# Two more down projections as seven products of halves, beside the scan

## The edit

The down products of the runs (0, 0, 0) and (0, 1, 1) join `HALVED_DOWN`. Their sums of the hidden activations are made in stages of their own (`hidsum`), none before the stage `gmlp` of the scan beside them. One of the four sums is written over the half of `hid` that it is made from, and the other three go to the places of `uv`, `ex7` and `part_sums`. The order of the first two sums changes for all halved down runs.

```diff
--- before.py
+++ after.py
@@ -50,7 +50,8 @@
 
 HALVED = {(0, 0, 1): range(1, 11), (1, 0, 0): range(1, 11), (1, 0, 1): range(2, 11)}
 HALVED_Z = {(0, 1): (0, 1, 2, 3, 4, 5, 8, 9), (0, 0): (0, 1, 2, 3, 4, 5, 8, 9)}
-HALVED_DOWN = [(1, 0, 0), (1, 0, 1)]
+HALVED_DOWN = [(0, 0, 0), (0, 1, 1), (1, 0, 0), (1, 0, 1)]
+BESIDE_SCAN = [(0, 0, 0), (0, 1, 1)]
 LENT = 4
 
 
@@ -222,6 +223,24 @@
                 out.append(("inv", stage[2]))
             ready.discard(stage[2])
         out.append(stage)
+    return out
+
+
+def with_hidden(plan):
+
+    out, ready, waiting = [], set(), {run: [] for run in BESIDE_SCAN}
+    for stage in plan:
+        out.append(stage)
+        run = None
+        if stage[0] == "gmlp" and stage[1] == 0:
+            run = (0, 0, 0) if stage[2] else (0, 1, 1)
+            ready.add(run)
+        elif stage[0] == "up" and stage[1:4] in waiting:
+            run = stage[1:4]
+            waiting[run].append(("hidsum", *stage[1:]))
+        if run in ready and run in waiting:
+            out += waiting[run]
+            waiting[run] = []
     return out
 
 
@@ -339,7 +358,7 @@
     for p in range(4):
         plan += [("down", *run, p, i) for i in range(len(DOWN_K))] + [("square", 0, p, "h"), ("gsquare", p)]
     plan += [("xsum",), ("xnorm",)]
-    return with_halves(with_inverses(plan)) + second_order()
+    return with_halves(with_hidden(with_inverses(plan))) + second_order()
 
 
 def second_order():
@@ -405,7 +424,7 @@
                 self.last_halved[run_of(stage)] = self.slab[n]
                 if sums_follow(stage):
                     self.summed_at[n] = len(self.summed_at)
-                    self.set_of[n] = int(kind == "up") if kind in ("gate", "up") else self.summed_at[n] % 2
+                    self.set_of[n] = int(kind == "up") if kind in ("gate", "up") else 1 if stage[1:4] in BESIDE_SCAN else self.summed_at[n] % 2
                     self.set_free[n], self.set_read[n] = set_freed[self.set_of[n]], set_read[self.set_of[n]]
             if kind == "halves":
                 self.halves_at[stage[2]] = len(self.halves_at)
@@ -516,6 +535,8 @@
             elif kind == "vada":
                 if stage[3] == 0:
                     self.ada_slab[stage[1:3]] = len(self.ada_slab)
+            elif kind == "hidsum":
+                self.count_hid(stage)
             elif kind == "vsum":
                 self.a += 1
                 self.ada_at[stage[1:]] = self.a
@@ -536,7 +557,7 @@
 
     def count_hid(self, up):
 
-        if up[1:4] in HALVED_DOWN:
+        if up[1:4] in HALVED_DOWN and (up[0] == "hidsum" or up[1:4] not in BESIDE_SCAN):
             self.hid_halves[up[1:]] = len(self.hid_halves) + 1
 
 
@@ -856,8 +877,15 @@
         halves = [shaped(work[:, uv_at + i * 4 * P:uv_at + i * 4 * P + 4 * P], 4, P) for i in range(4)]
         z_halves = [shaped(ex7[:, 2 * i:2 * i + 2, :].rearrange("p a b -> p (a b)"), 4, P) for i in range(4)]
         hid_of = hid.rearrange("p (k e) c -> p k e c", e=2)
-        hid_sums = [shaped(work[:, lf_at + i * KF // 2 * P:lf_at + (i + 1) * KF // 2 * P], KF // 2, P) for i in range(4)]
+        hid_sums = [[work[:, lf_at + (i * KF // 2 + k) * P:lf_at + (i * KF // 2 + k + 1) * P] for k in range(KF // 2)] for i in range(4)]
         assert lf_at + 2 * KF * P <= uv_at
+        left = [shaped(work[:, uv_at:uv_at + KD * L], 2 * KD, P)[:, k, :] for k in range(2 * KD)]
+        left += [ex7[:, k // 2, k % 2 * P:k % 2 * P + P] for k in range(16)] + [part_sums[:, 0, 0, :]]
+        in_place = [[hid[:, 2 * k, P:2 * P] for k in range(KF // 2)], *(left[i * KF // 2:(i + 1) * KF // 2] for i in range(3))]
+
+        def hid_sums_of(run):
+
+            return in_place if run in BESIDE_SCAN else hid_sums
 
         def ring_place(k):
 
@@ -1324,7 +1352,7 @@
                             up = ("up", *stage[1:4], ks.stop - 1)
                             pe.wait_ge(ev_d, at.up_at[up[1:]])
                             pe.wait_ge(hid_halved, at.hid_halves[up[1:]])
-                            s1, s2, s3, s4 = (one[:, ks, :] for one in hid_sums)
+                            s1, s2, s3, s4 = (one[ks] for one in hid_sums_of(stage[1:4]))
                             (a11, a12), (a21, a22) = ([hid_of[:, ks, e, t * P:t * P + P] for e in range(2)] for t in range(2))
                         else:
                             h_ready(KD - 1)
@@ -1336,7 +1364,7 @@
 
                             many = weight.shape[1]
                             for k in range(many):
-                                one, other = weight[:, k, :], act[:, k, :]
+                                one, other = weight[:, k, :], act[k] if type(act) is list else act[:, k, :]
                                 last = nc.tensor.matmul(ps[:, b, place * P:place * P + P], *((other, one) if tokens_first else (one, other)),
                                                         start=(k == 0 and (first or kind != "down")),
                                                         stop=(k == many - 1 and sums_follow(stage)), skip_group_check=True)
@@ -2068,16 +2096,14 @@
                     if up[1:] not in at.hid_halves:
                         return
                     p, run = up[4], up[1:4]
-                    s1, s2, s3, s4 = (one[:, p, :] for one in hid_sums)
+                    s1, s2, s3, s4 = (one[p] for one in hid_sums_of(run))
                     (a11, a12), (a21, a22) = ([hid[:, 2 * p + e, t * P:t * P + P] for e in range(2)] for t in range(2))
                     if p == 0 and HALVED_DOWN.index(run):
                         before = HALVED_DOWN[HALVED_DOWN.index(run) - 1]
                         dve.wait_ge(fb_slab, at.last_halved["down", *before] + 1)
                     dve.wait_ge(ev_d, at.up_at[up[1:]])
-                    tt(s1, a21, a22, add).then_inc(dve_own, 1)
-                    first = S.next(dve_own)
-                    tt(s3, a21, a11, sub)
-                    dve.wait_ge(dve_own, first)
+                    own(tt(s3, a21, a11, sub))
+                    own(tt(s1, a21, a22, add))
                     own(tt(s2, s1, a11, sub))
                     tt(s4, a12, s2, sub).then_inc(hid_halved, 1)
 
@@ -2217,6 +2243,8 @@
                                 last = stt(xs[s][:, 2 * p + c, :], sil[:, which, c * L:c * L + L],
                                            mod[:, l, (2, 8)[j] * KD + 2 * p + c, s:s + 1], xs[s][:, 2 * p + c, :], mul, add)
                             last.then_inc(ev_d, 1)
+                    elif kind == "hidsum":
+                        halve_hid(("up", *stage[1:]))
                     elif kind == "up":
                         b = done()
                         l, s, j, p = stage[1:]
@@ -2224,7 +2252,8 @@
                         dve.wait_ge(ev_a, copied)
                         tt(hid[:, 2 * p:2 * p + 2, :], sil[:, nth % 2, :].rearrange("p (c n) -> p c n", c=2),
                            ps[:, b, :].rearrange("p (c n) -> p c n", c=2), mul).then_inc(ev_d, 1)
-                        halve_hid(stage)
+                        if stage[1:4] not in BESIDE_SCAN:
+                            halve_hid(stage)
                     elif kind == "down" and stage[5] == len(DOWN_K) - 1:
                         b = done()
                         l, s, j, p = stage[1:5]
```

## The computation

```python
def _swiglu(h, w1, w3, w2):          # h 256x1024, w1 and w3 1024x2816, w2 2816x1024
    return (jax.nn.silu(h @ w1) * (h @ w3)) @ w2

for l in range(DEPTH):
    lat = lat + 0.5 * ml[2] * _swiglu(_modulate(lat, ...), *ffn1)      # run (l, 0, 0)
    cx = cx + 0.5 * mc[2] * _swiglu(_modulate(cx, ...), *ffn1)         # run (l, 1, 0)
    out_cx, s_f, s_b = _token_mixer(h_cx, ...)                         # scan (l, 1)
    out_lat, _, _ = _token_mixer(_modulate(lat, ...), ..., s_f, s_b)   # scan (l, 0)
    lat = lat + 0.5 * ml[8] * _swiglu(_modulate(lat, ...), *ffn2)      # run (l, 0, 1)
    if not last:
        cx = cx + 0.5 * mc[8] * _swiglu(_modulate(cx, ...), *ffn2)     # run (l, 1, 1)
```

## The kernel as it stood

| what | us |
|---|---|
| median of three runs | 2989.33 |
| lowest and highest | 2986.47, 2992.79 |
| the profiled execution's own time | 2988.4 |
| its span in the profile | 2986.5 |
| TensorE matmuls busy (PE) | 2817.0 (94%) |
| VectorE busy (DVE) | 1155.4 (39%) |
| ScalarE busy (ACT) | 556.1 (19%) |
| GpSimd busy (POOL) | 621.8 (21%) |

### One profiled run, no edit

One profiled execution on the slowest core, in us unless ns is written; L12 is line 12 of the kernel. 1 busy time (PEld: TensorE's weight loads), 2 busy tenths in 40 slices (PEclk: granted clock), 3 DMA queues, 4 the chain that ended last, 5 costly groups with the idle time before them and its releaser, 6 DMA issues.

```text
span 2986.5 us, 42182 instructions
## 1 busy us (share of the span) xinstructions
PE 2817.0 (94%) x18274; PEld 2423.2 (81%) x18274; DVE 1155.4 (39%) x2204; ACT 556.1 (19%) x856; POOL 621.8 (21%) x584
## 2 busy tenths in 40 slices
PE   8999999999999999999999999999999999866766
PEld 6888988889888899899988888889988888533433
DVE  3865235452433334745214344435355312210111
ACT  2101222124211101010033116210012330100000
POOL 0001411122121075068601210038800000000000
PEclk9999999999999999999999999999999999988878
DMA  9764543344443556764544444365433328899998
GB/s 406 297 263 163 175 150 134 121 141 171 140 141 127 196 199 229 272 219 166 183 147 143 139 153 143 130 224 170 165 135 130 105 91 351 381 432 430 430 430 371
DMA packets 74155, 641.62 MB, mean 215 GB/s; under 512 B 8304, under 2 KB 9584, under 8 KB 17648
## 3 DMA queue, kind: packets, MB, share of 16 engines
q1 hardware_dynamic: 71376, 631.55, 56.5%
q10 hardware_dynamic: 2592, 7.33, 0.6%
HBM read 637.80 MB, written 1.05 MB: 214 GB/s over the span
## 4 chain that ended last, share of the span: by engine, by line
PE 86%; DMA 12%; DVE 1%; issue 0%; ACT 0%; POOL 0%; SPq 0%; DVEq 0%; POOLq 0%; ACTq 0%
PE ps L1364 27%; PE ps L1340 20%; PE ps L1386 13%; DMA work<-in_w_moe 11%; PE ps L1561 7%; PE ps L1397 3%; PE ps L1591 2%; PE ps L1374 2%; PE ps L1145 2%; PE ps L1450 1%; PE ps L1167 1%; PE ps L1568 1%; PE ps L1272 1%; PE ps L1536 0%; PE ps L1539 0%; DMA ring<-in_w 0%
## 5 line engine op out<-in xcount | busy, mean ns | idle before, releaser
L2760 POOL TENSOR_TENSOR ring<-ring 128x512 f32<-128x512 f32 (+1 forms) x294 | 374.2, 1301 | 783.0 <-DMA ring<-in_w 315.7
L1364 PE MATMUL ps<-ring 128*128 128x256 f32 x2368 | 517.4, 380 | 0.6 <-ACT ring L1784 0.6
L1364 PEld LDWEIGHTS ps<-ring 128*128 128x128 f32 x2368 | 447.3, 190 | 63.2 <-issue 2.4
L2029 DVE TENSOR_TENSOR work<-work,ps 128x128 f32<-128x128 f32 (+3 forms) x534 | 185.6, 386 | 714.6 <-PE ps L1340 349.2
L1340 PE MATMUL ps<-work,ring 128*128 128x128 f32 x3312 | 385.8, 275 | 0.3 <-POOL work L2760 0.3
L1386 PE MATMUL ps<-work,ring 128*128 128x256 f32 x1760 | 385.5, 380 | 0.0
L1340 PEld LDWEIGHTS ps<-work,ring 128*128 128x128 f32 x3312 | 377.6, 192 | 0.5 <-POOL work L2760 0.5
L1386 PEld LDWEIGHTS ps<-work,ring 128*128 128x128 f32 x1760 | 332.5, 190 | 46.2 <-issue 2.1
L1364 PE MATMUL ps<-h,ring 128*128 128x256 f32 x1408 | 310.7, 382 | 6.5 <-ACT h L1784 2.9
L1364 PEld LDWEIGHTS ps<-h,ring 128*128 128x128 f32 x1408 | 265.8, 191 | 47.0 <-issue 5.7
L2029 DVE TENSOR_TENSOR work<-work 128x128 f32<-128x128 f32 (+4 forms) x566 | 261.6, 511 | 52.1 <-ACT eb L1812 24.9
(11 more groups left out here) (315 smaller groups left out, 2655.6 us busy)
## 6 DMA issues: line engine op xcount, KB each, us to landing
ring<-in_w SPq DMA_DIRECT2D x210, 1024.0 KB, 4.9
work<-in_w_moe SPq DMA_DIRECT2D x22, 4096.0 KB, 33.5
ring<-in_w_moe SPq DMA_DIRECT2D x22, 4096.0 KB, 33.4
ring<-in_w_in SPq DMA_DIRECT2D x80, 1024.0 KB, 4.9
work<-in_w_ada SPq DMA_DIRECT2D x40, 1024.0 KB, 6.1
ring<-in_w_ada SPq DMA_DIRECT2D x32, 1024.0 KB, 5.1
ring<-in_w SPq DMA_DIRECT2D x28, 768.0 KB, 4.2
ring<-in_w_out SPq DMA_DIRECT2D x16, 1024.0 KB, 5.1
```

Source lines behind the costliest of these rows:

```text
L1364: last = nc.tensor.matmul(ps[:, b, c * L:c * L + L], w[:, k * L + c * P:k * L + c * P + P], hs[cols][:, k, :], start=(k == 0), stop=(k == ...
L2029: return nc.vector.tensor_tensor(o, i0, i1, op)
L2760: return nc.gpsimd.tensor_tensor(o, i0, i1, ALU.subtract)
```

## Forecast, written ahead of the run

TensorE was taken to bound the kernel where the change acts. From 2989.3 us, minus 16 saved, plus waits of 9.6 and 7.6, came about 2990; it predicted 2989 us, 8 in 10 between 2978 and 2998.

## On the chip

The kernel now needs 0.61% more time.

| what | before | after |
|---|---|---|
| median, us | 2988.68 (4 runs) | 3006.92 (4 runs) |
| lowest to highest, us | 2986.47 to 2992.79 | 3005.24 to 3008.49 |
| span in the profile, us | 2986.5 | 3006.7 |
| PE busy, us | 2817.0 | 2808.9 |
| DVE busy, us | 1155.4 | 1220.0 |

The ratio is 1.0061, with a 95% interval of 1.0049 to 1.0073: the change costs 18 us. Lines after L57 are shifted in the kernel after: the plain down product is L1414 and the halved one L1368, the weights' differences are L2789, GpSimd's product of decays and keys is L2817 and L2819, and VectorE's `tensor_tensor` is L2057.

The account below looks back on a forecast made before the run.

Parts of the forecast that it names:

- TensorE bounds the kernel there, and both runs save 16 us: Both layer-0 down runs: TensorE busy throughout; a plain run takes 75.0 us, as halves 67.0 us; two runs save 16 us.
- GpSimd works in program order: GpSimd, both down runs: the product of decays and keys holds up subtractions that TensorE wants, sixth slab first, fourth slab second.
- The other side: GpSimd in both down runs: it fits the product in with little wait; ends near 2978 us; chance of faster 0.25.
- GpSimd takes the product up at about 568 us; TensorE waits 9.6 and 7.6 us: First run: product ends 577.6, subtractions 581.6, wanted about 572; second: subtractions end 942.4, wanted 934.8.
- The waits cost what they last: TensorE in both down runs: the sum added just the waits, 9.6 and 7.6 us, with no term for the clock.
- The sums of the hidden halves, the write in place and the lent slot are off the path: VectorE in both runs: sums and write in place cost about 12 us a run, off the path; the ring lends a slot.
- The rival to the slower side: VectorE, sums ahead of decays: 4 us further behind each run, waits grow equally; ends at 2998 us; chance of slower 0.25.

## Looking back

### Why the prediction missed

The measured outcome, 18 us slower, has one main cause: the subtractions added to GpSimd do not fit there beside the scan's last product of decays and keys (fifteen instructions, 9.5 us). TensorE waits 26.1 us for GpSimd and loses another 5.7 us at the lower clock behind the waits, where the multiplication as seven products of halves saves 14.4. The prediction had 17.2 us of the waits. What it lacked of them, 8.9 us, comes from VectorE: the same subtractions slow it to 40% of its speed just where the scan needs it, so that GpSimd gets its product late. With the subtractions cut to next to nothing (16 columns each, so that the output is no longer right) and the last head's product moved from GpSimd to VectorE, the kernel took 2975.9 us, 12 us less than before and 31 us less than with the full change.

The waits and the clock account for every kernel that was run. Waits are TensorE's two, for GpSimd's differences or for the scan's keys. The mark is TensorE's first matmul behind the second down run; the clock is what the matmuls behind the two waits took beyond their time at full clock; what is left of the mark is the same within 0.5 us (us; all but the median are of the profiled execution):

| what was changed in the kernel after | median | mark | waits | clock | left |
|---|---|---|---|---|---|
| nothing | 3006.9 | 1016.9 | 26.1 | 5.7 | 985.1 |
| last head's product moved to VectorE | 3007.5 | 1015.7 | 27.5 | 3.3 | 984.9 |
| differences of three slabs narrow | 2996.0 | 1004.4 | 15.5 | 3.9 | 985.0 |
| both of these | 2996.5 | 1006.8 | 15.9 | 5.6 | 985.3 |
| awaited differences ahead of the product | 2996.1 | 1006.2 | 17.4 | 4.0 | 984.8 |
| all differences narrow | 2989.9 | 997.8 | 8.3 | 4.5 | 985.0 |
| all narrow, and product moved | 2975.9 | 985.3 | 0.4 | 0.0 | 984.9 |

In the kernel before, the mark is at 998.7, 13.7 us above the 985.0: the 14.4 that are saved, less a new wait of 1.1 that every changed kernel has.

- *TensorE bounds the kernel there, and both runs save 16 us.* Right, but a little large. The timeline gives 6.26 us for a halved slab of 8 blocks and 4.68 for one of 6, against 6.91 (32 records of a plain one, 545.55 to 552.46) and 5.18 (the same at 24 records): 8 x 0.65 + 4 x 0.50 = 7.2 us a run, 14.4 in all. The count of records in a window of 10 us takes in some that are cut by its edges, and for short records that share is larger.
- *GpSimd works in program order, so the product of decays and keys delays the differences behind it, at the sixth slab of the first run and the fourth of the second.* Right in place and mechanism: both waits are there, and nowhere else. With those differences set ahead of the product, TensorE waited 17.4 us for the scan's keys instead, and the kernel took 2996.1 us. The other side, that GpSimd fits the product in with little wait and the kernel ends near 2978, did not come.
- *GpSimd takes the product up at about 568 us; TensorE waits 9.6 and 7.6 us.* This is the step that failed. The product began at 572.9 us, and the waits were 15.7 and 10.4 us: 8.9 us more. The prediction took VectorE's decays (the small instructions that make the exponents which GpSimd's product waits for) at the speed that they had with GpSimd idle. Beside GpSimd's subtractions, fifteen `tensor_tensor` of 128x128 took 707 ns each instead of 280, and a decay 12.2 us instead of 4.5 (551.5 to 563.7, against 553.4 to 557.9). In the second run twelve of them took 5.74 us instead of 2.51. With the differences of only three slabs cut to 16 columns the fifteen were at 285 ns again, the waits 8.2 and 7.3 us, and the kernel took 2996.0 us. That the first of these is so near the predicted 9.6 is in part luck: the product then began at 565.2 and not at 568, and TensorE wanted the differences at 570.5 and not at 572.
- *The waits cost what they last.* The second step that failed: the sum put the clock behind a wait at nothing, without a reason. TensorE's granted clock fell to 1.2 GHz in both waits and stayed there for some 5 us of work behind each. Against the same records at full clock that is 2.7 us in the first run (4.21 for 2.17, 1.45 for 0.83) and 3.0 in the second (5.49 for 2.84, 1.39 for 1.06).
- *The sums of the hidden halves, the write in place and the lent slot are off the path.* Borne out, taken together: the run with GpSimd all but idle had them all and was 12 us faster than before. Not all of it was off the way to the product, though: in the second run the last of the hidden sums stand ahead of the first decay, which begins 1.0 us behind the start of the down run instead of 0.3.
- *The rival to the slower side* was that VectorE falls 4 us behind in each run, to 2998 us. Its direction was right, and so nearly was its size, 8 us of longer waits where 8.9 came; its reason was not. In the first run the sums ahead of the second decay added 2.4 - 0.9 = 1.5 us, GpSimd's subtractions 7.7 us, by which the product began later (572.87) than with the three slabs narrow (565.21). The time still came out 9 us above 2998, for the clock and the smaller saving.

The sum by what the traces show: - 14.4 + 26.1 + 5.7 + 1.1 (the new wait of TensorE, at the first slab of the output projection, 634.85 us, whose releaser the profile does not show) = 18.5 us at the end of the second run, where the timeline has 1016.86 against 998.66, 18.2 us later. The spans, of one execution each, differ by 20.2 and the medians by 18.2; where the 2 us behind 1017 us come from stays open.

VectorE's loss fits what the Trainium skill says on its page "SBUF — State Buffer", section "Who interferes with whom": a VectorE instruction with two inputs in SBUF contends with a GpSimd instruction that reads SBUF, and one with at most one such input does not, unless it runs in a two-port mode, which a copy can enter. The trace agrees. In the second gate and up stretch of the kernel after (VectorE, 907.8 to 912.9 us), GpSimd's subtractions run from 907.85 to 911.7; the row with one input in PSUM, at 910.08, is at its usual 687 ns. The four with both in SBUF, from 910.80 on, take 479 ns on average, against 292 for the same four with GpSimd idle (926.9 to 928.3 us): one took 1.04 us, the others 0.29, as GpSimd had stopped by then:

```profile
L2057 DVE TENSOR_TENSOR work<-work 128x128 f32<-128x128 f32 x4 | 1.9, 479 | 0.1
L2057 DVE TENSOR_TENSOR work<-work,ps 128x512 f32<-128x512 f32 x1 | 0.7, 687 | 3.7 <-PE ps L1392 3.7
```

The fall of the clock fits the Trainium skill's page "TensorE: Matmul & The Clock Gate", section "What's actually happening", by which the throttled state is the default and activity releases it: the granted clock was 0.50 in the waits and 1.00 again some 5 us after work resumed.

### What to carry to other kernels

Saving work on the busiest engine by giving it to a quiet one has to be priced on that engine's whole list, with what stands ahead of it in its order, and on its neighbour: VectorE and GpSimd slowed each other here where both had their inputs in SBUF, so a chain through VectorE must be timed with GpSimd busy. A rise of GpSimd's busy share from 21% to 24% of the span said nothing of this; the price was all in two windows of some 30 us. Moving the work from one of the two engines to the other did not help as long as both stayed busy there, and each wait that TensorE takes on is to be counted with the slow clock behind it: 1.5 to 3.0 us for each of the twelve waits of 3 to 19 us here.

### What the runs showed of the hardware

- VectorE's small `tensor_tensor` with both inputs in SBUF went from 280 to 707 ns beside a stream of GpSimd subtractions of 128x512, and even one of 128x2 from 161 to 1045 ns. GpSimd lost far less: three subtractions in 4.10 us instead of 3.72. It is not always so: one of the fourteen short instructions of GpSimd's product took 2.24 us instead of 0.45, beside a VectorE instruction of 128x1792 that took 2.17 us (944.85 us), against 2.03 with GpSimd idle.
- VectorE's copy of 128x128 from SBUF to SBUF, with one input, was slowed as well: 1.02 us beside GpSimd's subtractions, 0.22 without.
- A wait of TensorE of 5.2 us cost as much clock as one of 15.7: 18 records took 4.21 us behind either, and 2.17 at full clock. The price did not follow the length of the wait: behind waits of 3.1, 8.2, 10.4 and 19.4 us it was 1.6, 1.6, 3.0 and 1.7 us.
